# The second block's input projections in pairs of 512 columns, high-half products first

**Profiler page.** The page is one execution under the profiler, slowest core; times in us unless marked ns, Lnnn a source line. Parts: engine busy times, 40 slices in busy tenths (PEclk is TensorE's granted clock), DMA queues, the critical chain, the costliest instruction groups (busy, mean ns, idle before and its releaser), DMA issues.

```text
span 1605.6 us, 30348 instructions
## 1 busy us (share of the span) xinstructions
PE 1588.7 (99%) x11934; PEld 1507.4 (94%) x11934; DVE 1254.8 (78%) x1944; ACT 960.6 (60%) x1229; POOL 245.5 (15%) x333
## 2 busy tenths in 40 slices
PE   8999999999999999999999999999999999999999
PEld 8999999999999999988888888999999888899997
DVE  6975467999999888777777777887899565779974
ACT  7886565555565777655555555786655357565542
POOL 0000000002666788511101110000000000100000
PEclk9999999999999999999999999999999999999999
DMA  8435353776555665777888786634555554345553
GB/s 315 156 135 188 117 198 125 231 238 230 201 191 198 199 207 199 267 254 253 253 258 253 251 253 234 233 131 141 197 194 203 202 173 151 129 166 206 210 188 127
DMA packets 73806, 323.41 MB, mean 201 GB/s; under 512 B 8664, under 2 KB 9048, under 8 KB 55745
## 3 DMA queue, kind: packets, MB, share of 16 engines
q1 hardware_dynamic: 58736, 285.18, 52.3%
q0 software_dynamic: 5568, 19.38, 3.8%
q10 hardware_dynamic: 9360, 16.92, 2.8%
HBM read 303.62 MB, written 17.83 MB: 200 GB/s over the span
## 4 chain that ended last, share of the span: by engine, by line
PE 86%; DVE 10%; ACT 2%; DMA 2%; issue 1%; ACTq 0%; SPq 0%; DVEq 0%
PE bank L656 15%; PE bank L658 15%; PE bank L657 15%; PE bank L1067 7%; PE bank L1069 7%; PE bank L1068 7%; PE bank L998 4%; PE bank L1002 4%; PE bank L1001 4%; DVE lo_u L2447 3%; PE bank L1010 2%; DVE oh L2460 1%; DVE wlo L2059 1%; DVE pos L2344 1%; DVE nl L2041 1%
## 5 line engine op out<-in xcount | busy, mean ns | idle before, releaser
L1709 ACT ACTIVATE hi_u<-raw_u 128x1024 fp32r<-128x1024 f32 x256 | 271.6, 1061 | 232.9 <-PE bank L1067 142.6
L2059 DVE TENSOR_TENSOR wlo<-raw,whi 128x2048 fp32r<-128x2048 f32 (+1 forms) x142 | 314.9, 2217 | 81.9 <-PE bank L656 70.9
L1471 ACT ACTIVATE whi<-raw 128x2048 fp32r<-128x2048 f32 x137 | 263.6, 1924 | 74.2 <-PE bank L656 67.4
L998 PE MATMUL bank<-xh,hi_u 128*128 128x256 f32 x1024 | 287.0, 280 | 2.8 <-DVE lo_u L2447 2.3
L1001 PE MATMUL bank<-xl,hi_u 128*128 128x256 f32 x1024 | 281.6, 275 | 0.0
L1002 PE MATMUL bank<-xh,lo_u 128*128 128x256 f32 x1024 | 281.6, 275 | 0.0
L2447 DVE TENSOR_TENSOR lo_u<-raw_u,hi_u 128x1024 fp32r<-128x1024 f32 x192 | 238.5, 1242 | 33.5 <-PE bank L998 23.0
L656 PE MATMUL bank<-nh,whi 128*128 128x256 f32 x904 | 250.0, 277 | 0.5 <-DVE wlo L2059 0.3
L657 PE MATMUL bank<-nl,whi 128*128 128x256 f32 x904 | 248.6, 275 | 0.0
L658 PE MATMUL bank<-nh,wlo 128*128 128x256 f32 x904 | 248.6, 275 | 0.0
L998 PEld LDWEIGHTS bank<-xh,hi_u 128*128 128x128 f32 x1024 | 196.4, 192 | 5.6 <-issue 3.3
(11 more groups left out here) (452 smaller groups left out, 3432.0 us busy)
## 6 DMA issues: line engine op xcount, KB each, us to landing
raw<-in_weights SPq DMA_DIRECT2D x138, 1024.0 KB, 4.8
raw_u<-in_experts SPq DMA_DIRECT2D x256, 512.0 KB, 4.1
aside<-a_out ACTq DMA_DIRECT2D x64, 256.0 KB, 3.4
a_in<-aside POOLq DMA_DIRECT2D x64, 256.0 KB, 3.7
const<-in_const SPq DMA_DIRECT2D x1, 1409.0 KB, 9.1
const<-in_const POOLq DMA_DIRECT2D x1, 1409.0 KB, 9.3
h<-in_x SPq DMA_DIRECT2D x2, 512.0 KB, 5.3
raw<-in_weights SPq DMA_DIRECT2D x2, 512.0 KB, 7.5
```

The source lines that it names most:

```text
L998: mm = pe.matmul(out, w[0][:, kp], x_hi, start=(k == 0), stop=False)
L1471: a(A(whi[:, n % HIGH, :], raw[:, n % RAW, :], ACT.Copy), S("weights_hi"))
L1709: a(A(hi_u[:, u % HIGH_U, :], raw_u[:, u % RAW_U, :], ACT.Copy), S("unit_high"))
L2059: v(V.tensor_tensor(wlo[:, n % LOW, place], raw[:, n % RAW, place], whi[:, n % HIGH, place].bitcast(F32), ALU.subtract), S("weights_split" ...
```

**Starting point.**

| | before |
|---|---|
| median of 3 runs | 1606.02 us (1605.56 to 1606.73) |
| the profiled execution's own time | 1607.37 us |
| its span | 1605.6 us |
| TensorE matmul busy | 1588.7 us, 99% |
| VectorE busy | 1254.8 us, 78% |
| ScalarE busy | 960.6 us, 60% |
| chain that ended last | TensorE 86%, VectorE 10%, ScalarE 2%, DMA 2% |

**Task.**

```python
def second_block(x, ...):
    h = x
    for layer in range(2):
        hn = rms_norm(h, mix_norm_g[layer])
        h = h + (even_mixer if layer % 2 == 0 else odd_mixer)(hn, ...)
        h = h + conv_ffn(rms_norm(h, ffn_norm_g[layer]), ...)

def even_mixer(hn, w_in, ...):          # 8 stick-breaking heads, 4 retention heads
    sb_q, sb_k, sb_v, r_q, r_k, r_v, r_g = split(hn @ w_in)
    out_a = stick_breaking_attention(rms_norm(sb_q), rms_norm(sb_k), sb_v)
    out_b = rms_norm(retention(rope(r_q), rope(r_k), r_v)) * silu(r_g)
    return concat(out_a, out_b) @ w_out

def odd_mixer(hn, w_in, ...):           # gated linear attention, 4 heads, chunks of 64
    g_q, g_k, g_v, g_r, g_a = split(hn @ w_in)
    log_alpha = log_sigmoid(g_a @ w_alpha + b_alpha) / 16
    o = gla_chunked(g_q, g_k, g_v, log_alpha)
    return (rms_norm(o) * silu(g_r)) @ w_out
```

**Change tried.** The first ten 256-column chunks of each mixer become five pairs of 512 columns. A slot now holds half of the rows (512) of 512 columns of the weight; two successive slots fill two banks, one for each token block, with products of 512 columns (24 for each slot), and both banks are closed at the end of the second slot. Save in the even mixer's first pair and the odd mixer's first slot the products with the slot's high part stand first and those with its low part last. ScalarE drains a bank of a pair with one instruction of 512 columns in place of two of 256. The order of drains, splits, rotary steps and bank turns is adapted: the extra work passed to a slot (`between`) stands between its high and low products, `ga` has its own four steps after the first slot, two turns of the list are passed over ahead of the second odd pair, and the host packs the weights to match.

```diff
-         + [("norm4", 4), ("even", 6), ("sbT", 4), ("even", 1), ("sbz0", 4), ("even", 3), ("sbR0", 4), ("retT", 4), ("sbz1", 4),
+         + [("norm4", 4), ("even", 6), ("sbT", 4), ("even", 2), ("sbz0", 4), ("even", 2), ("sbR0", 4), ("retT", 4), ("sbz1", 4),
             ("even", 1), ("rscore", 3), ("", 5), ("rscore", 1), ("even", 1), ("rout", 1), ("", 5), ("rout", 1), ("", 2),
             ("even", 1), ("sbR1", 4), ("", 1), ("even", 1), ("", 1), ("sbout", 1), ("rT", 2), ("sbout", 1)]
          + residual_turns("res2", 5, "up0")
-         + [("up0", 1), ("spread5", 1), ("up0", 20), ("res3", 4), ("norm6", 2), ("odd", 1), ("norm6", 2), ("ga", 1), ("odd", 1), ("spread6", 1),
-            ("gx", 2), ("odd", 2), ("cum", 4), ("dec", 1), ("odd", 2), ("glaT", 4)]
-         + 4 * [("gscore", 2), ("gstate", 2), ("odd", 1), ("gout", 2)] + [("odd", 2), ("gT", 2), ("res4", 1), ("gT", 2)]
+         + [("up0", 1), ("spread5", 1), ("up0", 20), ("res3", 4), ("norm6", 2), ("odd", 2), ("norm6", 2), ("ga", 1), ("spread6", 1),
+            ("gx", 2), ("", 2), ("odd", 2), ("cum", 4), ("dec", 1), ("odd", 2), ("glaT", 4)]
+         + 2 * [("gscore", 2), ("gstate", 2), ("odd", 2), ("gout", 2), ("gscore", 2), ("gstate", 2), ("", 2), ("gout", 2)] + [("odd", 2), ("gT", 2), ("res4", 1), ("gT", 2)]
          + residual_turns("res4", 7, "up1", 1)
          + [("up1", 1), ("spread7", 1), ("up1", 20), ("res5", 4)])
 EVEN = [0, 1, 3, 4, 5, 6, 2]
 TURNED = (2, 3, 5, 7)
+PAIRED = 10
 PIECES = [1, 1, 4, 4, 1, 4, 2, 4]
...
                 for tb in range(TB):
                     mm = product(bank[:, tb * T:(tb + 1) * T], w, src, tb, ready if tb == 0 else {}, order)
                 close(mm)
+                free_slot()
+            pair = []
+            def pair_rows(i, w, src, tbs=range(TB)):
+                for tb in tbs:
+                    for k in (2 * i, 2 * i + 1):
+                        mm = three(pair[tb][0][:, :], [x[:, k, tb * P:(tb + 1) * P] for x in src],
+                                   [by_turns(p[:, k % 4, :]) for p in w], k == 0, k == KD - 1)
+                return mm
+            def open_pair(stage, i):
+                pair[:] = [(open_(stage, i + tb), cur["b"]) for tb in range(TB)]
+            def close_pair(ins, tb):
+                cur["b"] = pair[tb][1]
+                close(ins)
+            def half_of_pair(stage, i, name, j, src, between=None):
+                n = SLOT_OF[name] + j
+                rows_ = range(4 * (i % 2), 4 * (i % 2) + 4)
+                pe.wait_ge(S("weights_hi"), n + 1)
+                if i % 2 == 0:
+                    open_pair(stage, i)
+                w_hi, w_lo = [[by_turns(w[:, (k % 4) * 512:(k % 4 + 1) * 512]) for k in rows_] for w in (whi[:, n % HIGH, :], wlo[:, n % LOW, :])]
+                for tb in range(TB):
+                    out, tok = pair[tb][0][:, :], slice(tb * P, (tb + 1) * P)
+                    for k in rows_:
+                        freeing(pe.matmul(out, src[0][:, k, tok], w_hi[k % 4], start=(k == 0), stop=False))
+                        pe.matmul(out, src[1][:, k, tok], w_hi[k % 4], start=False, stop=False)
+                if between:
+                    between()
+                pe.wait_ge(S("weights_split"), n + 1)
+                for tb in range(TB):
+                    for k in rows_:
+                        mm = pe.matmul(pair[tb][0][:, :], src[0][:, k, tb * P:(tb + 1) * P], w_lo[k % 4], start=False, stop=(k == KD - 1))
+                    if i % 2:
+                        close_pair(mm, tb)
                 free_slot()
             xn = (xh, xl)
...
                         norm_T(4, h, i)
                 for tb in range(TB):
                     up_half(P - 2 + j, last[j], 1, tb)
-            w = slot("even", 0)
-            bank = open_("even", 0)
-            of_even = cur["b"]
-            rows_of(4, 0, bank, outs_N(bank), w, normed[4])
+            w = slot("even", 0, 512, 4)
+            open_pair("even", 0)
+            drained("norm4", 0)
+            pair_rows(0, w, normed[4])
             drained("peer", 2, 3)
             for i in range(2, 4):
                 norm_T(4, h, i)
-            for i in range(1, 4):
-                mm = rows_of(4, i, bank, outs_N(bank), w, normed[4])
-            cur["b"] = of_even
-            close(mm)
+            drained("norm4", 1)
+            pair_rows(1, w, normed[4])
+            free_slot()
+            w = slot("even", 1, 512, 4)
+            for i in range(2, 4):
+                drained("norm4", i)
+                for tb in range(TB):
+                    mm = pair_rows(i, w, normed[4], (tb,))
+                    if i == 3:
+                        close_pair(mm, tb)
             free_slot()
             def head_norms():
...
                         mm = pe.matmul(out[:, P:T], v[1], sbW[:, hd, T:T + P], start=False, stop=True)
                 close(mm)
-            for i in range(14):
-                if i:
+            for i in range(2, 14):
+                if i < PAIRED:
+                    half_of_pair("even", i, "even", i, normed[4])
+                else:
                     chunk("even", i, "even", i, normed[4])
                 if i == 5:
                     head_norms()
...
             ffn(0, "res3")
-            w = slot("odd", 0)
-            bank = open_("odd", 0)
-            of = cur["b"]
-            rows_of(6, 0, bank, outs_N(bank), w, normed[6])
+            w = slot("odd", 0, 512, 4)
+            open_pair("odd", 0)
+            drained("norm6", 0)
+            pair_rows(0, w, normed[6])
             drained("res3", 2, 3)
             for i in range(2, 4):
                 norm_T(6, h, i)
-            rows_of(6, 1, bank, outs_N(bank), w, normed[6])
-            w_ga = slot("odd", 1)
-            ga = open_("ga", 0)
-            of_ga = cur["b"]
-            for i in range(2):
-                rows_of(6, i, ga, outs_T(ga)[:1], w_ga, normed[6])
-            for i in range(2, 4):
-                mm = rows_of(6, i, bank, outs_N(bank), w, normed[6])
+            drained("norm6", 1)
+            pair_rows(1, w, normed[6])
+            free_slot()
+            w = slot("odd", 1)
+            bank = open_("ga", 0)
+            of = cur["b"]
+            for i in range(4):
+                mm = rows_of(6, i, bank, outs_T(bank)[:1], w, normed[6])
             cur["b"] = of
             close(mm)
             free_slot()
-            for i in range(2, 4):
-                mm = rows_of(6, i, ga, outs_T(ga)[:1], w_ga, normed[6])
-            cur["b"] = of_ga
-            close(mm)
-            free_slot()
             def odd(i, between=None):
+                if i < PAIRED:
+                    half_of_pair("odd", i, "odd", 1 + i, normed[6], between)
+                    return
                 w = slot("odd", 1 + i)
                 bank = open_("odd", i)
                 of = cur["b"]
...
-            n = SLOT_OF["odd"] + 2
-            pe.wait_ge(S("weights_hi"), n + 1)
-            w_hi, w_lo = [w.rearrange("p (k n) -> p k n", k=KD) for w in (whi[:, n % HIGH, :], wlo[:, n % LOW, :])]
-            bank = open_("odd", 1)
-            of = cur["b"]
-            x_hi, x_lo = normed[6]
-            for k in range(KD):
-                freeing(pe.matmul(bank[:, 0:T], x_hi[:, k, 0:P], by_turns(w_hi[:, k, :]), start=(k == 0), stop=False))
-                pe.matmul(bank[:, 0:T], x_lo[:, k, 0:P], by_turns(w_hi[:, k, :]), start=False, stop=False)
-            pe.wait_ge(S("weights_split"), n + 1)
-            for k in range(KD):
-                pe.matmul(bank[:, 0:T], x_hi[:, k, 0:P], by_turns(w_lo[:, k, :]), start=False, stop=(k == KD - 1))
-            spread_roots(6)
-            mm = product(bank[:, T:2 * T], (w_hi, w_lo), normed[6], 1)
-            cur["b"] = of
-            close(mm)
-            free_slot()
+            half_of_pair("odd", 1, "odd", 2, normed[6], lambda: spread_roots(6))
             pe.wait_ge(S("walpha_loaded"), 16)
             pe.wait_ge(S("ga_ready"), 1)
...
                     close(pe.matmul(bank[:, 0:P], kgT[:, hd, tb * P:(tb + 1) * P], qgT[:, hd, tb * P:(tb + 1) * P],
                                     start=True, stop=True))
-                drained("odd", 4 + hd)
+                drained("odd", 4 + 2 * (hd // 2), 5 + 2 * (hd // 2))
                 bank = open_("gstate", 2 * hd)
                 for tb in range(TB):
                     mm = pe.matmul(bank[:, tb * T:(tb + 1) * T], kc[0:HALF, tb, hd * P:(hd + 1) * P], v[tb][0:HALF, :],
...
             def even_out(i):
                 bank = full("even", i)
                 dst = ev[EVEN[i // 2]]
+                if i < PAIRED:
+                    drain(A(dst[:, i % 2, :], bank[:, :], ACT.Copy, scale=root[:, i % 2:i % 2 + 1]), "even", i)
+                    return
                 by_token(lambda tb: dst[:, tb, (i % 2) * T:(i % 2 + 1) * T], bank, ACT.Silu if i in (10, 11) else ACT.Copy, "even", i)
             for i in range(4):
...
```

(67 more changed lines are left out.)

**Effect.** About level: a run takes 0.28% more time than it did.

The changed kernel takes 1611.68 us (median of 20 runs, 1607.49 to 1614.56), the kernel before on the same chips 1606.79 us (20 runs, 1605.56 to 1609.10): the ratio is 1.0028 (95% interval 1.0022 to 1.0034). It is 4.9 us slower, where 1605.2 us was forecast.

The account below looks back on a forecast made before the run. TensorE was taken to bound both mixers, its matmuls back to back. The terms -3.6 - 0.3 + 2.3 + 0.8 = -0.8 us gave 1605.2 us, range 1602.2 to 1607.6.

Parts of the forecast that it names:

- The gain of the wider products: Both mixers: twenty-four 512-column products replace forty-eight of 256, 5.18 us a slot against 5.36; 0.18 us each, 3.6 over twenty.
- The wait at the first scores: Odd mixer: TensorE waits about 2.3 us while ScalarE drains bank 4, four transposed banks, then bank 5.
- its own terms, 0.6 + 2.5 - 0.9: Odd mixer: about 0.6 + 2.5 us of ScalarE drains from bank 4's close, 0.9 us before TensorE runs dry.
- A wait costs its own length: Odd mixer: the wait entered the sum as +2.3 us, with no term for a lower clock.
- The even mixer gives back 0.8 us at the suffix sums: TensorE comes 1.8 us earlier against 0.7 us slack; VectorE's chain moves only part of that, about 0.8 us waiting.
- A longer filler at the start saves 0.3 us: Start of both mixers: a longer filler for TensorE may save 0.3 us.

**Why the prediction was wrong.**

The changed kernel took 1611.68 us, 4.9 us more than the kernel before. The main cause is one position in ScalarE's fixed order in the odd mixer. With pairs, both banks close at the end of the pair's second slot, but ScalarE still drained the first bank of the third pair ahead of the four banks of transposed heads. It stood idle for 5.15 us before a bank that was not yet full, with ready work behind it; TensorE then stood idle for 2.80 us at the first scores, and behind that it ran at half its clock for about 6 us. With these drains exchanged, and nothing else, the kernel took 1606.97 us in place of 1611.68, which is 1.0001 of before (0.9992 to 1.0010).

Point by point:

- *The gain of the wider products.* Forecast 0.18 us a slot. Right: a paired slot takes 5.17 us against 5.36, which is 0.19 us, and about 3.8 us over twenty slots.
- *The wait at the first scores.* The forecast named the place and the cause, ScalarE standing at the pair's first bank, and gave 2.3 us (its own terms, 0.6 + 2.5 - 0.9, come to 2.2); it was 2.80. The first bank's drain takes 0.69 us, not 0.6, and starts at 1351.74 us, and another 0.36 us pass between the end of the last drain (1354.95) and the first score (1355.31).
- *A wait costs its own length.* This is the step that failed by most. The forecast added the wait to the sum and went on at full speed. Behind the idle stretch TensorE's granted clock was 0.50 until about 1361.5 us: scores, first states and the next slot took 9.92 us where they take 6.95 with the clock at 1.00. With 24 useless products put into the wait, and nothing else changed, the scores started no earlier, the clock stayed at 1.00, and the kernel took 1609.76 us, 1.9 us less. The term of 2.3 us should have been 2.8 for the wait and 2 to 3 for the clock.
- *The even mixer gives back 0.8 us at the suffix sums.* The place was right and the wait 1.00 us, but VectorE's chain, which was forecast to follow TensorE's gain in part, did not: counted from the start of the mixer, TensorE came 1.4 us earlier and the masked softplus ended 0.2 us later. And another loss was missed: the transposes of the normed heads wait 0.45 us and then last 0.9 us longer. In all the even mixer was forecast to gain about 1.1 us (half of the slots' 3.6 and of the filler's 0.3, less 0.8), and it lost 0.20.
- *A longer filler at the start saves 0.3 us.* Wrong on the sum. TensorE's own 0.69 us of idle time in the even mixer's first products is gone, but the last norm transposes now stand behind 2.6 us of products, not 1.3, and VectorE's squares and the roots behind them start 1.2 us later. (The head products, which the change puts ahead of a low half, still start 0.8 us earlier, but TensorE reaches their transposes 2.3 us earlier.) With the norm transposes moved forward by half a step, that chain started 1.2 us earlier and the even mixer was 1.24 us shorter by its trace, nearly all of it at the head transposes; the wait at the suffix sums stayed at 1.00 us. The median, 1611.86 us, did not show the gain. With pairs in the even mixer alone this mixer stands at +0.19 us by the trace: it gains nothing.
- *The end of the odd mixer* was not considered: the gates' drains, now at the end of their pair, put a table load of 1.28 us and 1.41 us of drains ahead of the last two outputs, and TensorE waits 0.54 us there.

By the traces the second block lost 0.20 + 4.23 = 4.4 us where the forecast had it gain 0.8. Of these 5.2 us the clock makes up 3.0, the even mixer 1.3, the longer wait 0.5, the end of the odd mixer 0.5 and the residual adds ahead of it 0.4; a gain that was not forecast goes off, since the first state takes 1.06 us at the full clock where it took 1.86 before. These terms come to 4.9 us. The traced executions differ by 5.5 us (the medians by 4.9), and the rest, 1.1 us, lies in the first block. In five traces of changed kernels the first block stood between -0.23 and +1.98 us from the kernel before, though its code is the same in all, and it moves mostly where VectorE makes low halves between 320 and 390 us. There TensorE in the changed kernel's trace goes from 0.35 us ahead to 2.0 us behind, and its waits for these halves, from 300 to 410 us, sum to 2.2 us against 0.5. Whether this is chance from execution to execution or follows from the different program was not tried and stays open; 28 runs of the kernel before lay between 1605.34 and 1608.88 us, a spread of the same size. By the traces it is also why the kernel with pairs in the even mixer alone measured +1.9 us where its two mixers show +0.55.

**What to carry to other kernels.**

When a result becomes ready later, go through every engine's fixed order for the instruction that now waits for it, and move what is ready in front of it: here one such line cost 4.7 us, more than the 3.8 us that the twenty faster slots had gained. Price a new idle stretch of TensorE at more than its length when the granted clock falls behind it. A longer filler helps the engine that it fills, and delays every chain whose first step stands behind it.

**What the runs showed of the hardware.**

After 2.80 us without work TensorE ran at a granted clock of 0.50 (1.2 GHz) for about 6 us from its restart; in the trace of the kernel whose norm transposes stand half a step earlier, an idle stretch of the same length was followed by a low clock only about 2 us after TensorE had started again, and for some 3.5 us. The next slot took 6.79 us in the one and 6.97 us in the other, against 5.28 us at the full clock. The wait of 0.50 us at the first state, in the kernel with the drains exchanged, and of 1.00 us at the suffix sums of the even mixer left the clock at 1.00.

512-column products start 0.216 us apart and 256-column products 0.112 us, so two narrow ones cost 0.007 us more than a wide one. The Trainium skill, "TensorE: Matmul & The Clock Gate", section "Wait — 56ns, not 53.3ns?", gives 215.7 ns for 512 columns and 426.7 ns at the lower clock, and the traces agree with 0.216 and 0.43 us.
